# Early gates multiplied from the accumulator, and a third set of one-hots, in a transformer block with PEER experts

### What does this kernel compute?

```python
def peer_ffn(x, w_q, sub_keys, u_emb, v_emb):
    ...
        e = i1 * PEER_N_KEYS + i2
        gate = jax.nn.softmax(cv, axis=-1)
        act = jax.nn.gelu(jnp.einsum('thkd,td->thk', u_emb[e], xb).astype(f32), approximate=False)
        return jnp.einsum('thk,thkd->td', (gate * act).astype(xb.dtype), v_emb[e])
```

### What does the change do?

The gate tiles and ScalarE's copy to them are gone; VectorE's multiply of the early part reads the accumulator bank, and still waits for ScalarE's count `gate_copy`, which now stands for the late part alone. TensorE waits for `gate_mul` instead of `gate_copy` before it writes a bank again. The one-hots have three sets instead of two, the third in the place of the gate tiles, and VectorE prepares them three steps ahead instead of two.

```diff
--- before.py
+++ after.py
@@ -44,7 +44,7 @@
 H2_PAIR_SLOTS = 1
 HIGHS = 5
 AHEAD = HIGHS + 3
-HOT_SETS = 2
+HOT_SETS = 3
 SQ_RING = 4
 G_STEPS = P // 4
 NATIVE = range(9, 97, 2)
@@ -300,9 +300,8 @@
         cabf = at("cabf", [P, 2, PH * TOPK], O + 157)
         pick = at("pick", [P, 3, PH * TOPK], O + 158)
         gsum = at("gsum", [P, 2, PH], O + 159.5)
-        gate = [at(f"gate{i}", [P, 4, P], O + 152 + 4 * i) for i in range(2)]
         iota = at("iota", [P, P], O + 159.5625)
-        hot = at("hot", [P, HOT_SETS, 2, 4, P], O + 160.125)
+        hot = [at(f"hot{i}", [P, 2, 4, P], O + kb) for i, kb in enumerate((160.125, 164.125, 152))]
         eqa = at("eqa", [P, PH, TOPK, TOPK], O + 160.125)
         rT = at("rT", [P, 3, P], 5)
         gfrow = at("gfrow", [P, D], O + 188.125)
@@ -1011,9 +1010,9 @@
 
                 pe.wait_ge(hot_ready, j + 1)
                 if j >= 2:
-                    pe.wait_ge(gate_copy, j - 1)
+                    pe.wait_ge(gate_mul, j - 1)
                 for t in range(4):
-                    mm = mul(ps[:, j % 2, t * P:(t + 1) * P], hot[:, j % HOT_SETS, 0, t], hot[:, j % HOT_SETS, 1, t])
+                    mm = mul(ps[:, j % 2, t * P:(t + 1) * P], hot[j % HOT_SETS][:, 0, t], hot[j % HOT_SETS][:, 1, t])
                 mm.then_inc(gate_mm, 1)
 
             def u_group(g):
@@ -1407,9 +1406,6 @@
 
             def gate_out(j):
                 act.wait_ge(gate_mm, j + 1)
-                if j >= 2:
-                    act.wait_ge(gate_mul, j - 1)
-                act.activation(flat(gate[j % 2]), ps[:, j % 2, :], ACT.Copy)
                 act.activation(W[:, 4 * EARLY:NK, 4 * j:4 * j + 4].rearrange("p e t -> p t e"),
                                ps[:, j % 2, :].rearrange("p (t e) -> p t e", t=4)[:, :, 4 * EARLY:NK], ACT.Copy).then_inc(gate_copy, 1)
             def weights_high(g):
@@ -1921,12 +1917,12 @@
                 if j >= HOT_SETS:
                     dve.wait_ge(gate_mm, j - HOT_SETS + 1)
                 shape = [P, 2, 4, P]
-                me.mark(dve.tensor_tensor(hot[:, j % HOT_SETS], iota[:].unsqueeze(1).unsqueeze(1).to_broadcast(shape),
+                me.mark(dve.tensor_tensor(hot[j % HOT_SETS][:], iota[:].unsqueeze(1).unsqueeze(1).to_broadcast(shape),
                                           rT[:, 0:2, 4 * j:4 * j + 4].unsqueeze(3).to_broadcast(shape), ALU.is_equal))
 
             def hots_scaled(j):
                 me.wait()
-                x = hot[:, j % HOT_SETS, 1]
+                x = hot[j % HOT_SETS][:, 1]
                 dve.tensor_tensor(x, x, rT[:, 2, 4 * j:4 * j + 4].unsqueeze(2).to_broadcast([P, 4, P]), ALU.mult).then_inc(hot_ready, 1)
 
             hots(0)
@@ -1934,6 +1930,8 @@
             hots_scaled(0)
             hots(1)
             hots_scaled(1)
+            hots(2)
+            hots_scaled(2)
 
             def gate_early(j):
 
@@ -1941,13 +1939,13 @@
                 if j == 0:
                     dve.wait_ge(at_copied, EARLY)
                 x = W[:, 0:4 * EARLY, 4 * j:4 * j + 4].rearrange("p e t -> p t e")
-                dve.tensor_tensor(x, x, gate[j % 2][:, :, 0:4 * EARLY], ALU.mult).then_inc(gate_mul, 1)
+                dve.tensor_tensor(x, x, ps[:, j % 2, :].rearrange("p (t e) -> p t e", t=4)[:, :, 0:4 * EARLY], ALU.mult).then_inc(gate_mul, 1)
             for j in range(G_STEPS):
-                if j + 2 < G_STEPS:
-                    hots(j + 2)
+                if j + 3 < G_STEPS:
+                    hots(j + 3)
                 lows_to(4 * (EARLY - 1) + AHEAD + j)
-                if j + 2 < G_STEPS:
-                    hots_scaled(j + 2)
+                if j + 3 < G_STEPS:
+                    hots_scaled(j + 3)
                 if j:
                     gate_early(j - 1)
             gate_early(G_STEPS - 1)
```

### Where does the old version spend its time?

How to read it: one execution, slowest core, us unless ns; L and a number is a source line. 1 busy time by engine, 2 the same in 40 slices (tenths; PEclk the granted TensorE clock), 3 DMA queues, 4 the chain that set the end, 5 groups by cost and what they waited for, 6 DMA issues and landing times.

```text
span 889.0 us, 9778 instructions; the slowest of 8 cores (874.4 to 889.0 us)
## 1 busy us (share of the span) xinstructions
PE 786.9 (89%) x3585; PEld 577.6 (65%) x3585; DVE 678.3 (76%) x1029; ACT 462.5 (52%) x704; POOL 66.1 (7%) x42
## 2 busy tenths in 40 slices
PE   7089999999799897797899999988999999888886
PEld 2067688884389873486566666655788876666664
DVE  1898898588546743377999649999999988768776
ACT  3043436451364221473344555556888876656764
POOL 0062000402313210000000000000000000000000
PEclk9579999898899998889999999999999999999998
DMA  8960146959443567974788875554999999999981
GB/s 267 322 193 0 43 147 174 322 151 300 112 80 121 172 207 253 344 254 173 265 293 300 292 288 191 189 181 151 288 334 325 327 319 323 317 292 335 311 323 52
DMA packets 65620, 207.39 MB, mean 233 GB/s; under 512 B 15778, under 2 KB 37026, under 8 KB 48036
## 3 DMA queue, kind: packets, MB, share of 16 engines
q1 hardware_dynamic: 65572, 206.75, 71.9%
HBM read 204.64 MB, written 2.10 MB: 233 GB/s over the span
## 4 chain that ended last, share of the span: by engine, by line
PE 50%; DVE 27%; DMA 18%; ACT 2%; issue 2%; SPq 1%; DVEq 0%; ACTq 0%
DMA raw<-in_v 11%; PE ps L632 9%; PE ps L634 9%; PE ps L633 9%; PE ps L686 9%; PE ps L1033 6%; DVE hot L1924 4%; DVE low_part L1807 3%; DMA ada<-in_adaT 3%; DVE kv L1521 3%; DVE W L1944 2%; DVE hot L1930 2%; DMA wo<-in_w_out 2%; PE ps L955 2%; PE ps L1048 2%
## 5 line engine op out<-in xcount | busy, mean ns | idle before, releaser
L1807 DVE TENSOR_TENSOR low_part<-raw,high_part 128x1024 fp32r<-128x1024 f32 x212 | 250.8, 1219 | 54.7 <-ACT high_part L1383 53.5
L1383 ACT ACTIVATE high_part<-raw 128x1024 fp32r<-128x1024 f32 x212 | 216.2, 1059 | 71.0 <-DMA raw<-in_v 53.1
L632 PE MATMUL ps<-high_part,wthl 128*128 128x512 f32 x256 | 104.8, 409 | 18.0 <-DVE low_part L1807 17.7
L633 PE MATMUL ps<-low_part,wthl 128*128 128x512 f32 x256 | 101.9, 398 | 0.0
L634 PE MATMUL ps<-high_part,wthl 128*128 128x512 f32 x256 | 101.7, 397 | 0.0
L1033 PE MATMUL ps<-raw,h2T 128*128 128x512 f32 x176 | 86.3, 614 | 0.0
L632 PE MATMUL ps<-high_part,h2hi 128*128 128x512 f32 x168 | 76.3, 454 | 6.8 <-DVE low_part L1807 6.8
L632 PE MATMUL ps<-hhi,whi 128*128 128x512 f32 x128 | 52.3, 408 | 26.6 <-DVE hlo L1491 26.6
L632 PEld LDWEIGHTS ps<-high_part,wthl 128*128 128x128 f32 x256 | 49.1, 192 | 39.4 <-issue 16.5
L1390 ACT ACTIVATE actg<-ps 128x512 f32<-128x512 f32 x32 | 36.3, 1135 | 63.4 <-PE ps L1033 50.2
L634 PE MATMUL ps<-high_part,h2lo 128*128 128x512 f32 x168 | 67.0, 399 | 0.0
(11 more groups left out here) (321 smaller groups left out, 1379.2 us busy)
## 6 DMA issues: line engine op xcount, KB each, us to landing
raw<-in_u SPq DMA_DIRECT2D x64, 1024.0 KB, 6.2
raw<-in_v SPq DMA_DIRECT2D x64, 1024.0 KB, 26.6
XH<-in_adaT SPq DMA_DIRECT2D x32, 512.0 KB, 6.5
wg<-in_w_own SPq DMA_DIRECT2D x4, 2048.0 KB, 16.8
wq<-in_w_q SPq DMA_DIRECT2D x2, 4096.0 KB, 35.4
ada<-in_adaT SPq DMA_DIRECT2D x3, 2048.0 KB, 22.1
XH<-in_xT SPq DMA_DIRECT2D x2, 2048.0 KB, 14.4
wraw<-in_w_kv SPq DMA_DIRECT2D x4, 1024.0 KB, 16.3
```

The source lines that it names most:

```text
L632: pe.matmul(o, wh, xh, start=start, stop=False)
L633: pe.matmul(o, wh, xl, start=False, stop=False)
L1383: act.activation(high_of(n).rearrange("p a n -> p (a n)"), raw_of(n).rearrange("p a n -> p (a n)"), ACT.Copy).then_inc(part_high, 1)
L1807: dve.tensor_tensor(low_of(i), raw_of(i), high_of(i).bitcast(F32), ALU.subtract).then_inc(low_dve, 1)
```

### What were the times without the change?

| | |
|---|---|
| median of 3 runs | 884.62 us (882.01 to 938.98) |
| the profiled execution | 890.79 us, span of its slowest core (5) 889.0 us |
| PE (TensorE) busy | 786.9 us, 89% |
| DVE (VectorE) busy | 678.3 us, 76% |
| ACT (ScalarE) busy | 462.5 us, 52% |
| DMA | 233 GB/s over the span |

### Faster or slower?

Run time went up by 4.9%.

| | before | after |
|---|---|---|
| median | 884.62 us | 931.22 us (926.49 to 932.3) |
| ratio of after to before | | 1.0489, 95% interval 1.0448 to 1.0529 |
| profiled execution | 890.79 us | 932.3 us, span of its slowest core (2) 930.5 us |
| PE busy | 786.9 us, 89% | 792.7 us, 85% |
| DVE busy | 678.3 us, 76% | 680.4 us, 73% |

The kernel became slower by 43 us (0.0489 x 884.62; the interval gives 40 to 47 us); the two medians themselves differ by 46.6 us. The profiled execution of before is a slow one (mean granted clock 0.939 to 0.953 on its cores, where the fast ones of this kernel in the experiments show 0.959 to 0.976), as is the one of 938.98 us that the ratio leaves out, but its clock is 1.00 in the gate steps, so that only these are compared between the two traces. VectorE's busy time hardly moved: it waits more, it does not work more.

A forecast was written before the change was run, and what follows sets the result against it. VectorE was taken to bound the gate steps. Stalls of 34 us, less 3 us at the start, plus 5 us at the end gave +36 us; less 2 us later, 884.6 + 34 = 918.6 us, range 908 to 930.

The forecast's parts named there:

- The removed copy is not on the path: Gate steps: dropping ScalarE's 598 ns copy takes nothing off the path, and no VectorE operation goes away.
- VectorE's multiply costs the same from the accumulator: Early gates on VectorE: the multiply with an operand in the accumulator was taken to cost what it did, 715 ns.
- A stall of about 1.25 us in each of 27 passes, 34 us: Passes 2 to 28: VectorE waits for 1.16 us of matmuls plus some 0.1 us of signals, 34 us in all.
- The third set saves a step, 3 us: Start of the gate steps: the third set is built in VectorE's 4.26 us of idle time, saving 3 us.
- At the end of the gate steps 5 us are given back, and 2 us are taken off behind them: Matmuls of steps 29 to 31 follow the last one-hots, costing 5 us; vanishing waits for low parts later save 2 us.
- Little is recovered later: Behind the gate steps: TensorE busy 30.00 of 30.00 us, DMA share 0.99, so little of the loss returns; 2 us off.
- The way to the other side: Gate steps: step j's matmuls precede the chain's closing, VectorE never waits, 3 us saved, 881.6 us; chance of faster 0.03.

### Why was the prediction right, and what it sized too small?

The forecast was 918.6 us with a range of 908 to 930 and slower at 0.92. The median is 931.22 us; the ratio of 1.0489, applied to 884.62 us, gives 927.9 us. The direction and the mechanism held, and the loss of 43 us was forecast as 34, and the median itself lies 1.2 us above the range.

**The cause.** The kernel lost its time to a ring between two engines that the change closed. TensorE writes step j's gates only when VectorE has read those of step j-2 from the same bank. VectorE's very next operation, the one-hots j+3, overwrites the set that step j's products are reading, so it waits for them. VectorE bounds this part of the kernel (29.83 of 30 us busy before), so every wait counts. In the trace VectorE's one-hots waited 45.1 us in 29 waits for the products, where they had waited 4.9 us in 2; the one-hots, first to last, took 137.8 us instead of 96.5. With the one-hots built two steps ahead in the three sets, everything else of the change kept, VectorE waits for products a pass older; the time was 0.9976 of before (0.9948 to 1.0005). With two sets in place of three in that kernel, and nothing else altered, the ring is closed again: 920.6 us where it had been 872.38.

**The removed copy is not on the path.** Right. ScalarE's 598 ns copies are gone, its busy time fell by 16 us, and nothing got faster by it: with the ring opened and the copies gone, the kernel took the time of before (0.9976). The copies of before, core 5, 526 to 626 us (busy us, mean ns, idle before), show ScalarE waiting in front of them:

```profile
L1412 ACT ACTIVATE gate<-ps 128x512 f32<-128x512 f32 x32 | 19.1, 598 | 36.8 <-DVE W L1944 34.6 <-PE ps L686 2.2
```

**VectorE's multiply costs the same from the accumulator.** Right, even a little less: 696 ns against 715.

**A stall of about 1.25 us in each of 27 passes, 34 us.** This is the term that was mis-sized. The mechanism was right, the size off in two ways. First, at the full clock the idle time is 1.31 us: 0.15 us from the end of the early gates to the products, 1.13 us of products and 0.03 us to the one-hots. And two operations of VectorE in a row overlap by 0.09 us, which a wait takes away (537.14 + 0.71 = 537.85, and the next starts at 537.76; core 5 of before, start and duration):

```profile
537.14 0.71 DVE L1944 TENSOR_TENSOR W<-W,gate 128x256 f32<-128x256 f32 x1
537.76 1.21 DVE L1924 TENSOR_TENSOR hot<-iota,rT 128x1024 f32<-128x1024 f32 x1
```

So the shortest pass grew by 3.86 - 2.49 = 1.37 us, and one with a low part by 1.40 (548.82 - 543.93 = 4.89, against 3.49): 27 x 1.39 = 37.5 us. Second, the clock was left out. TensorE now waits in most passes, and the granted clock fell from 1.00 to between 0.77 and 0.89 in most 15 us stretches of the gate steps. Eight products last up to 2.05 us instead of 1.13 there, and lie in the chain; a whole u unit lasts up to 3.58 us instead of 1.88 and makes the next products start late. On core 2 the 27 waits are 42.0 us, 6.6 us more than 27 x 1.31. Together 44 us where 34 were summed; less some 2 us for the third set this is near the 41.3 us that the one-hots, first to last, took longer.

The Trainium skill ("TensorE: Matmul & The Clock Gate", section "A second HAM failure mode: psum-queue depth-cycling") tells of a kernel in which TensorE "micro-idles between MM groups frequently enough" for its clock to swing between two levels. This trace agrees: 22 waits of TensorE for the early gates, 0.16 to 2.4 us each, between groups of matmuls, and a clock of 0.77 to 0.89 where it had been 1.00. With the early gates moved ahead in the pass TensorE waited 28 times, 0.7 us at most, and with three sets built two steps ahead 14 times, 0.9 us at most; the clock was 1.00 in both. No run varied the clock by itself, so that these waits bring it down is not shown beyond this.

**The third set saves a step, 3 us.** Right in kind, a little large: VectorE's idle time at the start fell from 4.9 to 3.1 us, and with the third set alone the one-hots, first to last, took 2 us less. At the end of the kernel it can't be seen (0.9994 of before, 0.9975 to 1.0012).

**At the end of the gate steps 5 us are given back, and 2 us are taken off behind them.** The sum adds the 5 us to the loss, so that 3 us are left behind the last one-hots. The products of step 31 end 8.7 us after the start of the last one-hots where it was 4.2 before, 4.5 us more, as estimated. Most of that comes back: between two kernels that differ in the number of sets alone, one with the ring and one without, the time from the last one-hots to the end of the span differs by 1.6 us (264.3 against 262.7), against 3 summed.

**Little is recovered later.** Right: TensorE is busy 30.00 of 30 us behind the gate steps before and after, at a DMA share near 1.00. Between the same two kernels the one-hots, first to last, take 141.7 against 93.8 us, and the whole of these 47.9 us arrives at the end: 920.6 against 872.38 us.

**The way to the other side: the products come before the chain closes, and VectorE never waits.** It did not happen in the changed kernel. It nearly does when the early gates are moved ahead of the scaling and the low part: the wait fell from 1.31 us to 0.72 in passes without a low part and to none in the others, and the one-hots, first to last, took 102.6 us instead of 137.8, with a time of 1.0167 of before (1.0092 to 1.0242). The change as it stands puts the early gates last in the pass, right ahead of the one-hots, which need what the early gates release.

### What carries over to other kernels?

When a release moves from one engine to another, follow what the new one does next: if its next operation needs a result that only its own last operation set free, the two engines take turns, and more buffers do not help by themselves. Three sets built three ahead close the same ring as two sets built two ahead (1.0489 and 1.0527 of before); what opened the ring was a distance between filling and use that is smaller than the number of sets by one (0.9976). A third accumulator bank, which would free the products in another way, was not tried. Where such a chain can't be avoided, put independent work between its two ends, and count into its price the overlap of back-to-back operations and the lower clock of TensorE.

The Trainium skill ("Perfetto Trace Analysis", section "Matmuls") advises to let independent groups of matmuls rotate through different PSUM banks so that the evacuation of one overlaps the next group's matmuls. All kernels here rotate through two banks. These runs show a limit of that: once VectorE both frees the bank and builds the one-hots, two banks gave the overlap without a loss only where the one-hots had a spare set as well (0.9976 of before with it, 1.0527 without it).

### What did the runs show of the hardware?

- A VectorE multiply with 256 strided elements per partition took 696 ns with its second operand in the accumulator and 715 ns with it in SBUF; on the chip of the experiments three kernels that read the accumulator took 693 to 705 ns, and the one with ScalarE's copy 730. The Trainium skill ("Perfetto Trace Analysis", section "Optimizing Scalar/DVE Operations") gives about 60 ns of access overhead on SBUF and about 125 ns on PSUM, by which the read from the accumulator would be the dearer one; the measurement decides here.
- From the end of the early gates to the products it was 0.15 us (551.37 to 551.52), from the products back to the one-hots 0.03 us (552.65 to 552.68). In the trace of before the products had started 0.05 us after the end of the scaling, the figure that the prediction went by.
- The clock was 0.77 to 0.89 in most stretches in which TensorE stood still again and again, 22 times for the early gates and never longer than 2.4 us; it was 1.00 there before. Eight 128x128 products then lasted up to 2.05 us instead of 1.13.
